# Strassen-like products over 12 of 16 contraction chunks, with two input sums fetched in turn

**Trace summary.** How to read it: one execution, slowest core, us unless ns; L and a number is a source line. 1 busy time by engine, 2 the same in 40 slices (tenths; PEclk the granted TensorE clock), 3 DMA queues, 4 the chain that set the end, 5 groups by cost and what they waited for, 6 DMA issues and landing times.

```text
span 1018.6 us, 20283 instructions
## 1 busy us (share of the span) xinstructions
PE 1000.1 (98%) x7287; PEld 939.8 (92%) x7287; DVE 715.8 (70%) x1423; ACT 531.7 (52%) x1217; POOL 79.0 (8%) x156
## 2 busy tenths in 40 slices
PE   8999999999999999999999999999999999999995
PEld 6989999999999999999999999999999888888884
DVE  6988686876868677686867787767787655141685
ACT  6546455564645555464665776556677662111400
POOL 1520101001010010001010000000000000000000
PEclk9999999999999999999999999999999999999998
DMA  9142333232233313234321222231226543222423
GB/s 349 56 133 95 122 112 127 78 110 98 96 132 110 126 58 108 97 110 140 111 85 65 95 81 97 100 105 52 88 81 237 180 180 104 83 82 82 166 68 118
DMA packets 36258, 115.06 MB, mean 113 GB/s; under 512 B 9312, under 2 KB 9728, under 8 KB 33584
## 3 DMA queue, kind: packets, MB, share of 16 engines
q1 hardware_dynamic: 24208, 87.00, 24.8%
q0 software_dynamic: 11856, 27.14, 7.9%
q10 hardware_dynamic: 144, 0.26, 0.1%
HBM read 99.31 MB, written 18.29 MB: 115 GB/s over the span
## 4 chain that ended last, share of the span: by engine, by line
PE 95%; DMA 2%; DVE 1%; issue 1%; ACT 1%; SPq 0%; DVEq 0%; ACTq 0%
PE ps L1630 33%; PE ps L1640 27%; PE ps L1877 20%; PE ps L1842 5%; PE ps L1816 4%; PE ps L1800 2%; PE ps L1799 2%; DMA w_raw<-in_w_all 1%; PE ps L1862 1%; DMA pt<-in_w_ff 1%; PE ps L1721 1%; PE ps L1820 0%; DVE tb L1283 0%; DVE wl L1106 0%; DVE rows L1607 0%
## 5 line engine op out<-in xcount | busy, mean ns | idle before, releaser
L1630 PE MATMUL ps<-xh,wh 128*128 128x296 f32 (+1 forms) x864 | 261.3, 302 | 2.0 <-DMA pt<-in_w_ff 2.0
L1630 PE MATMUL ps<-xh,wl 128*128 128x296 f32 (+1 forms) x864 | 256.9, 297 | 0.0
L1630 PE MATMUL ps<-xl,wh 128*128 128x296 f32 (+1 forms) x864 | 256.8, 297 | 0.0
L1877 PE MATMUL ps<-wh,mix_parts 128*128 128x512 f32 x576 | 184.2, 390 | 0.0
L1630 PEld LDWEIGHTS ps<-xh,wh 128*128 128x128 f32 x864 | 163.4, 189 | 6.6 <-issue 2.9
L1630 PEld LDWEIGHTS ps<-xl,wh 128*128 128x128 f32 x864 | 163.7, 189 | 0.0
L1630 PEld LDWEIGHTS ps<-xh,wl 128*128 128x128 f32 x864 | 163.2, 189 | 0.0
L1106 DVE TENSOR_TENSOR wl<-w_raw,wh 128x1024 fp32r<-128x1024 f32 (+1 forms) x150 | 143.1, 954 | 19.5 <-ACT wh L841 8.1
L927 ACT ACTIVATE tb<-tb,small 128x256 f32<-128x256 f32 (+5 forms) x160 | 81.3, 508 | 93.4 <-DVE small L1302 64.8
L1877 PEld LDWEIGHTS ps<-wh,mix_parts 128*128 128x128 f32 x576 | 108.1, 188 | 22.4
L1877 PE MATMUL ps<-wl,mix_parts 128*128 128x512 f32 x320 | 124.5, 389 | 0.0
(11 more groups left out here) (196 smaller groups left out, 1732.0 us busy)
## 6 DMA issues: line engine op xcount, KB each, us to landing
w_raw<-in_w_all SPq DMA_DIRECT2D x106, 512.0 KB, 4.3
w_raw<-in_w_all SPq DMA_DIRECT2D x14, 1024.0 KB, 4.8
cbc<-c_rows POOLq DMA_DIRECT2D x16, 360.0 KB, 4.1
x_raw<-in_xT SPq DMA_DIRECT2D x7, 592.0 KB, 12.1
rows<-in_x_p POOLq DMA_DIRECT2D x4, 1024.0 KB, 5.3
out_y_p<-rows SPq DMA_DIRECT2D x16, 256.0 KB, 2.5
mix_rows<-mixT POOLq DMA_DIRECT2D x14, 288.0 KB, 2.4
rel_copies<-rel_rows POOLq DMA_DIRECT2D x8, 384.0 KB, 10.8
```

Of the source, the lines that this page charges most:

```text
L1630: ins = nc.tensor.matmul(ps[:, bank, result(tile, h)], a[f][:, w], b[:, ko, first:first + width], start=(ko == n_first and i == 0), stop=( ...
L1877: ins = nc.tensor.matmul(ps[:, bank, :], a, b[slot][:, w], start=(ko == 0 and i == 0), stop=(ko == KO - 1 and i == len(products) - 1))
```

**Starting point.**

| | us |
|---|---|
| median of 3 runs (lowest to highest) | 1019.59 (1019.33 to 1021.05) |
| profiled execution, its own time | 1020.12 |
| profiled execution, its span | 1018.6 |
| PE busy | 1000.1 (98%) |
| DVE busy | 715.8 (70%) |
| ACT busy | 531.7 (52%) |
| moved by DMA | 115.06 MB, 113 GB/s mean |

**Reference program.**

```python
D_MODEL, SEQ, DEC_SEQ, N_META = 2048, 512, 64, 16
def in_proj(h, w_in, b_f):
    z = jnp.einsum('bld,dc->blc', h, w_in)      # fq fk fv fg ff sq sk sv sg
    ...
    lf = jax.nn.log_sigmoid((ff + b_f).astype(jnp.float32))
def mix_prompt(h, w_in, b_f, sinks, rel_bias, w_out):
    fq, fk, fv, fg, lf, sq, sk, sv, sg = in_proj(h, w_in, b_f)
    fo = fox_prompt(fq, fk, fv, lf) * jax.nn.silu(fg)               # causal, with decay sums of lf
    so = swa_prompt(sq, sk, sv, sinks, rel_bias) * jax.nn.silu(sg)  # window, bias table by distance
    out = jnp.einsum('blc,cd->bld', jnp.concatenate([fo, so], axis=-1), w_out)
    return out, (fk, fv, lf.astype(h.dtype), sk[:, -WINDOW:], sv[:, -WINDOW:])
# mix_sample: the same for the 64 sample tokens with caches; then
# y = layer_norm(ALPHA * h + out, ln_g, ln_b)
```

**Modification.** CUT goes from 4 to 6 chunks, so that the block products cover 12 of 16 chunks and the plain units 2 chunks each (it was 4). Sum 7 stays in SBUF; sums 6 and 3 share one buffer (`sum_both`), are stored to DRAM once in the opening, and are loaded back in turn in every duo after the first: sum 3 when unit 1 is done, sum 6 when unit 7 is done. Sum 3 is made in the block x11 of the raw input and split only after unit 1 of the first duo. The order of the weight steps in a duo changes: `right_part` and `make_four` come sooner, `five_part` later, the next duo's `front_parts` behind the attention step of its unit. The gate terms move to another place and lose one buffer. The bias table is copied to 32 rows in place of 128 and read by four loads in place of two.

```diff
-CUT = KO // 4
+CUT = 3 * KO // 8
+REST = (KO - 2 * CUT) // 2
-BIAS_COPIES = FOX_PAIRS
+BIAS_COPIES, COPIES = FOX_PAIRS, CHUNK // 2
-MIX_PARTS = [(0, 2), (2, 5), (5, 8), (8, 12), (12, 14)]
+MIX_PARTS = [(0, 2), (2, 6), (6, 9), (9, 12), (12, 14)]
...
-        sum7_high, sum7_low, sum6_high, sum6_low, sum3_high, sum3_low = (
-            sb(f"sum{n}", [P, CUT, HALF], F32R) for n in ("7_high", "7_low", "6_high", "6_low", "3_high", "3_low"))
+        sum7_high, sum7_low = (sb(f"sum{n}", [P, CUT, HALF], F32R) for n in ("7_high", "7_low"))
+        sum_both = sb("sum_both", [P, 2, CUT, HALF], F32)
+        both_high, both_low = (sum_both[:, i, :, :].bitcast(F32R) for i in range(2))
...
@@ SyncE @@
             for f in range(2):
-                sp.wait_ge(w_low, f + 1)
+                sp.wait_ge(w_low, f + 3)
                 load_part(1, f, FRONT, front_loaded)
             for f in range(2):
-                sp.wait_ge(w_low, f + 3)
                 load_part(1, f, BACK, back_loaded)
+            sp.wait_ge(sum_low, 2)
+            sp.dma_start(sum_rows[0], sum_both[:]...).then_inc(sums_stored, 16)
             sp.wait_ge(back_low[0], 1)
             load_part(2, 0, BACK, back_loaded)
+            sp.wait_ge(sum_low, 4)
+            sp.dma_start(sum_rows[1], sum_both[:]...).then_inc(sums_stored, 16)
+            sp.wait_ge(sums_stored, 32)
             def load_next_front(d, f):
-                sp.wait_ge(*((four_made, d) if f == 0 else (right_low, d)))
+                sp.wait_ge(*((four_made, d) if f == 0 else (five_low, d)))
                 load_part(d + 1, f, FRONT, front_loaded)
...
+            def load_sums(i, used, loaded):
+                sp.wait_ge(unit_done, used)
+                sp.dma_start(sum_both[:]..., sum_rows[i]).then_inc(loaded, 16)
+            def load_three(d):
+                load_sums(1, UNITS * (d - 1) + 2, three_loaded)
+            def load_duo(d):
+                load_next_front(d, 0)
                 load_next_front(d, 1)
-                load_next_front(d, 0)
                 load_next_back(d)
+                load_sums(0, UNITS * (d - 1) + 8, six_loaded)
                 sp.wait_ge(back_low[0], d + 1)
                 load_part(d + 2, 0, BACK, back_loaded)
+            load_duo(1)
+            with sp.Fori(2, DUOS - 1) as d:
+                load_three(d)
+                load_duo(d)
+            load_three(DUOS - 1)
...
@@ ScalarE, first duo and each duo @@
+            def last_sum(st):
+                act.wait_ge(sum_made, 3)
+                act.wait_ge(unit_done, st.after(0, 1))
+                act.wait_ge(sums_stored, 16)
+                nc.scalar.activation(both_high, x_raw[:, first_x, early], ACT.Copy).then_inc(sum_high, 1)
                         if u == 1:
                             keep_first(st, k)
-                            five_part(d, (unit_done, st.after(k, 0)))
                         if u == 2:
                             right_part(d, (unit_done, st.after(k, 1)))
+                        if st.first and u == 2:
+                            last_sum(st)
                         if u == 3:
+                            five_part(d, (unit_done, st.after(k, 0)))
                             back_parts(d, 1, ...)
-                        if u == 7 and not last:
-                            front_parts(d + 1, (unit_done, st.after(k, 6)))
...
+                    if inside and u == 7 and not last:
+                        front_parts(d + 1, (unit_done, st.after(k, 6)))
@@ VectorE @@
-                nc.vector.tensor_tensor(raw3[:], x12, raw6[:], ALU.subtract).then_inc(sum_made, 1)
+                dve.wait_ge(gates_summed, 1)
+                nc.vector.tensor_tensor(x11, x12, raw6[:], ALU.subtract).then_inc(sum_made, 1)
...
                         if u == 2:
                             take_six(st, k)
+                            right_part(d)
                         if u == 3:
                             take_seven(st, k)
+                            make_four(d, (unit_done, st.after(k, 2)))
...
-                        if u == 2:
+                        if st.first and u == 3:
+                            last_sum()
+                        if u == 4:
                             five_part(d)
-                        if u == 4:
-                            right_part(d)
-                            make_four(d, (unit_done, st.after(k, 2)))
@@ TensorE @@
+            def rest(i):
+                return range(2 * CUT + i * REST, 2 * CUT + (i + 1) * REST)
                 elif u == 1:
+                        pe.wait_ge(six_loaded, 16 * d - 16)
-                    ins = block_product(SIDE, of_tile(1, A), (sum6_high, sum6_low), True, True)
+                    ins = block_product(SIDE, of_tile(1, A), (both_high, both_low), True, True)
-                    ins = plain(0, 0, duo[0], TOP, range((u - 2) * CUT, (u - 1) * CUT), None)
+                    ins = plain(0, 0, duo[0], TOP, rest(u - 4), None)
                 elif u == 7:
+                        pe.wait_ge(three_loaded, 16 * d - 16)
-                    ins = block_product(SIDE, of_tile(1, A), (sum3_high, sum3_low), True, False)
+                    ins = block_product(SIDE, of_tile(1, A), (both_high, both_low), True, False)
...
@@ GpSimd @@
-                for i, (a, b, lo, hi) in enumerate(((0, CHUNK, 0, 3 * CHUNK), (CHUNK, P, CHUNK, 2 * P))):
+                for a in range(0, P, COPIES):
+                    lo, hi = (0, 3 * CHUNK) if a < CHUNK else (CHUNK, 2 * P)
```

More of the change, by code:

```diff
@@ L153, in metas, with terms @@
     @staticmethod
+    def terms(g):
+        return 32 * g + 32
+    @staticmethod
     def metas(g, i):
@@ L189, in meta, with terms @@
         return tile == 0
+    @staticmethod
+    def terms(g):
+        return 32 * FOX_PAIRS + 64 * (g - FOX_PAIRS) + 64
     @staticmethod
@@ L312, in build @@
         sums_at = place[0]
-        sum7_high, sum7_low, sum6_high, sum6_low, sum3_high, sum3_low = (
-            sb(f"sum{n}", [P, CUT, HALF], F32R) for n in ("7_high", "7_low", "6_high", "6_low", "3_high", "3_low"))
-        raw7, raw6, raw3 = (sb(f"raw{n}", [P, CUT, HALF], F32, at=sums_at + 4 * CUT * HALF * (2 * i + 1))
-                            for i, n in enumerate((7, 6, 3)))
+        sum7_high, sum7_low = (sb(f"sum{n}", [P, CUT, HALF], F32R) for n in ("7_high", "7_low"))
+        sum_both = sb("sum_both", [P, 2, CUT, HALF], F32)
+        both_high, both_low = (sum_both[:, i, :, :].bitcast(F32R) for i in range(2))
+        raw7, raw6 = (sb(f"raw{n}", [P, CUT, HALF], F32, at=sums_at + 4 * CUT * HALF * (2 * i + 1))
+                      for i, n in enumerate((7, 6)))
         mix_parts = sb("mix_parts", [P, KO, 2 * NQ], F32R, at=x_at)
@@ L369, in build @@
         bias_rows = bias_rows.rearrange("p a b -> p (a b)")
-        gate_terms = sb("gate_terms", [P, 5, HALF], F32, at=keys_at)
-        z, e, u1, wk, az = (gate_terms[0:GATE_ROWS, i, :] for i in range(5))
+        gate_terms = sb("gate_terms", [P, 4, HALF], F32, at=tb_at + 2 * CUT * TOK * 4)
+        z, e, u1, az = (gate_terms[0:GATE_ROWS, i, :] for i in range(4))
+        wk = az
         def gate_half(terms, h):
             return terms[HD * h:HD * h + N_HEADS, :]
-        cT = sb("cT", [N_HEADS, C_LEN], F32, at=keys_at + 5 * TOK * 4)
+        cT = tb[0:16, 1, :, :].rearrange("p a b -> p (a b)")[:, 0:C_LEN]
         ones = cbc[0:16, 0, 0:TOK]
@@ L408, in build @@
         TOP, BOTTOM, SIDE = 0, 1, 7
+        sum_rows = nc.dram_tensor("sum_rows", [2, P, 2 * CUT * HALF], F32, kind="Internal").ap()
         c_rows = nc.dram_tensor("c_rows", [N_HEADS, C_LEN], F32, kind="Internal").ap()
         rel_rows = nc.dram_tensor("rel_rows", [N_HEADS, REL], F32, kind="Internal").ap()
-        rel_copies = nc.dram_tensor("rel_copies", [N_HEADS, P, REL], F32, kind="Internal").ap()
+        rel_copies = nc.dram_tensor("rel_copies", [N_HEADS, COPIES, REL], F32, kind="Internal").ap()
         mix_rows = nc.dram_tensor("mix_rows", [PAIRS, P, NQ], F32, kind="Internal").ap()
@@ L424, in build @@
         z_cleared = sem("z_cleared")
+        sums_stored, six_loaded, three_loaded = sem("sums_stored"), sem("six_loaded"), sem("three_loaded")
         sum_made, sum_high, sum_low = sem("sum_made"), sem("sum_high"), sem("sum_low")
@@ L589, in _ @@
             for f in range(2):
-                sp.wait_ge(w_low, f + 1)
+                sp.wait_ge(w_low, f + 3)
                 load_part(1, f, FRONT, front_loaded)
             for f in range(2):
-                sp.wait_ge(w_low, f + 3)
                 load_part(1, f, BACK, back_loaded)
+            sp.wait_ge(sum_low, 2)
+            sp.dma_start(sum_rows[0], sum_both[:].rearrange("p a b c -> p (a b c)")).then_inc(sums_stored, 16)
             sp.wait_ge(back_low[0], 1)
             load_part(2, 0, BACK, back_loaded)
+            sp.wait_ge(sum_low, 4)
+            sp.dma_start(sum_rows[1], sum_both[:].rearrange("p a b c -> p (a b c)")).then_inc(sums_stored, 16)
+            sp.wait_ge(sums_stored, 32)
```

(95 more changed lines are left out.)

**Outcome.** The edit cost 5.0% of the run time.

| | before | after |
|---|---|---|
| median, us | 1020.03 (4 runs, 1019.33 to 1021.05) | 1071.28 (4 runs, 1069.42 to 1072.42) |
| ratio | | 1.0504 (95%: 1.0492 to 1.0516) |
| profiled span, us | 1018.6 | 1070.9 |
| PE busy | 1000.1 us, 7287 matmuls | 1005.4 us, 7137 matmuls |
| DVE busy | 715.8 us (70%) | 763.6 us (71%) |

The kernel became 5% slower, although 150 matmuls are gone. Page of the kernel after: the chain, three groups of part 5 that answer to the earlier trace rows, and the fetches and front loads of part 6.

The account below looks back on a forecast made before the run. The prediction took TensorE to bound the kernel: 1019.6 - 19.6 (matmuls) + 5 (duos) + 7 (opening) = about 1012 us, set to 1010 us because both estimates leaned cautious, range 1000 to 1025.

Parts of the forecast that it names:

- So only matmul count pays, as long as nothing else begins to gate PE: Whole kernel: TensorE is 95% of the chain, so time falls only with fewer matmuls, 150 over 25 duos.
- the forecast 19.6: Matmul path of the duos: 150 matmuls removed at 0.131 us each, taking off 19.6 us.
- I estimate 0.2 us lost per duo, 5 us: Units 8 to 14: DVE gets the same weight work in less PE time, adding 5 us in all.
- VectorE's added work, 1.7 us per duo: Each duo: DVE handles 9,472 columns instead of 7,680, at 954 ns per 1,024, about 1.7 us more.
- The fetch of the sums fits: Units 2 to 6, 8.6 us plus some attention: a 1.82 MB fetch, 5.2 us plus 2 us start, fits narrowly.
- The opening, 7 us: Opening: longer sums on an already 81% busy DVE, a late third sum and the store add 7 us of PE waits.
- The strongest way to slower: Unit 7, 24 duos: sum fetch sharing engines with front weights takes 11 us; 36 us of waits, 1043 us; slower 0.20.
- the store's share of the opening: Opening: both sums' store must land before the second duo's front weights are fetched; part of the 7 us, not sized separately.

**Why the prediction was wrong.**

The prediction said 1010 us (1000 to 1025), faster. The kernel took 1071.3 us where it had taken 1020.0, outside the range and on the other side.

**Main cause.** The change moves TensorE's time within a duo and leaves the side work where it was. Block products grow from 12 to 18 matmuls, plain units shrink from 12 to 6. In duo 20 the time that TensorE needs for units 7 to 14 falls from 17.6 to 14.3 us, while VectorE's work there grows from 12.8 to 14.2 us, and the steps that TensorE waits for (the joins that free PSUM banks, the turned scores) stand in line behind it on VectorE and ScalarE; the stretch took 16.9 us. The 23 duos of the middle (2 to 24) took 731.4 us where their matmul count asks for 675.5, and 44.8 of these 55.9 us lie in units 7 to 14. With the front weight steps of both engines cut to half their width (the other columns left as they were), and nothing else changed, the same duos took 681.8 us and the kernel 1016.1 us: that the side steps gate TensorE is shown. Cut by a fifth (608 of 768 columns), which gives VectorE the work that it had before the change, the kernel took 1036.8 us and the middle 699.0: the added work is 32.4 of the 55.9 us. The remaining 23.5 us come with the old amount of work in the new unit lengths, order and fetches; with 8 chunks in the block products, so with the old unit lengths and all the rest of the change kept, the middle loses 10.3 us as well.

**"So only matmul count pays, as long as nothing else begins to gate PE": the condition failed, not the count.** 150 matmuls went, as forecast, at 0.136 us each: 20.4 us against the forecast 19.6.

**"I estimate 0.2 us lost per duo, 5 us": this is the step that failed.** The loss was 2.4 us per duo, 55.9 us in 23 duos. The prediction saw that the plain units were halved and that VectorE got the same work in less time, but it worked the 0.2 us out from no row; the only share of VectorE that it read for the duos was the mean of a long stretch, 73.5%. The number that counts is VectorE's work in the eight units of the second half, 12.8 us in 17.6 before, set against TensorE's new 14.3 us with the added work put in. With the 14.2 us measured after, that comes to 99%, which leaves no room for the waits between VectorE and ScalarE. The 12.8 and the 17.6 us stood in the trace of before. On whole-kernel numbers even the outcome doesn't show: VectorE is busy 70% before and 71% after. The Trainium skill says in "Perfetto Trace Analysis", section "Optimizing Scalar/DVE Operations", that ScalarE and VectorE can cause bubbles on other engines without being saturated, and that breaking up instructions may then help. The trace agrees with the first part (71% busy, PE waits of 2.0 us for a 0.46 us join); breaking up was not tried.

**VectorE's added work, 1.7 us per duo: right, with some luck.** In the 23 duos of the middle its busy time rose from 520.4 to 559.4 us, 1.7 us each. But the 954 ns taken for 1,024 columns was a mean over two widths; the timeline before has 0.69 us for 512 and 1.22 us for 1,024, which is 1.04 ns per added column and gives 1.9 us.

**The fetch of the sums fits: right in duration, but not free.** Forecast 5.2 us plus 2 us, measured 7.6 us in the median, and no block product waited for one. With the fetches taken away the kernel took 1065.4 us: they cost 5.9 us, which the sum had at nothing. The Trainium skill gives a fit in "DMA: Bandwidth & Descriptors", section "Anatomy of one DMA — SWDGE (gpsimd) path", of about 2.0 us plus bytes over 436 GB/s, for transfers that GpSimd issues; for 1.82 MB that is an estimate of 6.2 us. The fetches here are issued by SyncE on the hardware queue, and the measured 7.6 us decides.

**The opening, 7 us: half of what it was.** Opening and first duo lost 13.8 us. TensorE was idle for 17.9 us up to the start of duo 2 where it had been idle for 5.8. It waited once for 8.1 us (2.2 before) on VectorE's copy of the decay terms (cq), which stands behind the weight steps of duo 2, and three more times for 6.1 us in all. The forecast put part of the 7 us on the store of the sums. With the store moved behind the loads duo 2 started 1.9 us sooner and the kernel took 1071.1 us, no change that can be told, so the store is a small part. With half-width weight steps duo 2 started at 76.1 us in place of 83.9, which points to VectorE's and ScalarE's own steps; yet 7.0 us of the wait for the copy stayed. With 8 chunks, where the steps on the input sums are shorter too, that wait was 3.2 us and duo 2 started at 74.9 us. How the loss divides between these steps stays open, as the steps on the input sums were in no run cut by themselves.

**The strongest way to slower: right side, wrong mechanism.** It had unit 7 waiting for a sum fetch that shares its engines with the weights, 1043 us. No such wait exists in the trace. It should have been the one that the term of 5 us already named, VectorE's work in units 8 to 14.

**The new order of the weight steps was not judged at all.** Put back to the old order the kernel took 1097.9 us. With 12 chunks the new order is worth 26.6 us; with 8 chunks, all of the change but the coverage made the kernel 1034.8 us, 15 us slower than before. That part, of which order and fetches are the candidates, had no term in the sum but the store's share of the opening.

**The clock** adds to some of the waits. The matmuls issued at the half clock took about 12 us longer than their number at the usual spacing, against about 2 us before. The prediction had no term for it.

It stays open how the 10.3 us that the middle loses at 8 chunks divide between order, fetches and the rest, what VectorE's steps alone are worth, and whether moving the sums of the next duo into units 0 to 6 would win the 20 us.

**What to carry to other kernels.**

Where TensorE runs beside in-order side engines, saving matmuls in one part of a loop body takes time away from the side work of that part alone: add up VectorE's work between two points of the loop and compare it with TensorE's new time between the same points, not with a mean over the loop. In the duo looked at here 12.8 us of work in 17.6 us made no wait and 14.2 us in 14.3 us did, for short steps (joins, copies) that stand in line behind long ones. A transfer in the chain of waits is not yet a cost: taking 87 MB of fetches away gave back 6 us.

**What the runs showed of the hardware.**

TensorE's granted clock fell to half, 1.2 GHz, after some of its waits of about 2 us. The kernel after, around 145 us, shows the stretch with the wait, then one at the low clock.

```profile
143.00:148.60 5.60, 3.58 (x26) 3.34 (x26) 4.30 (x10) 3.77 (x8) 0.00 (x0) 0.99 0.18 73
148.60:152.00 3.40, 3.40 (x16) 3.40 (x15) 2.24 (x6) 2.19 (x6) 1.03 (x2) 0.51 0.32 116
```

In 3.4 us 16 matmuls started where the full clock has about 25. TensorE had been idle for 2.02 us up to 147.17 us. Between 87.1 us and the last 10 us that happened 6 times, each time soon after a wait of 1.75 to 2.18 us. It did not follow every such wait: the joins alone made TensorE wait 9 times (17.0 us in all), and after the 2.17 us up to 210.92 us the clock stayed at its full level. In the kernel before it didn't happen once between the start of duo 2 and the last 10 us. The Trainium skill ("TensorE: Matmul & The Clock Gate", "What's actually happening") says that the clock has these two levels and follows how busy the engine has been; the granted clocks here, 1.00 and about 0.5, agree.
